# Attention's homes in SBUF moved, its first loads issued earlier

## The chip, the cores and the metric

The kernel runs on all eight cores of one Trainium2 chip. Two cores share one batch row of 8192 tokens: each takes every other block of 128 queries and builds the keys and values of the whole row for itself, so no data passes between cores. The metric is the device time of the slowest core, in microseconds. Over three runs the kernel before took 1841.1 us as a median (1840.13 to 1841.51).

## The reference

One decoder layer with two groups of attention heads side by side. A single projection of the normalised input gives both groups and a gate.

```python
h = rmsnorm(x, norm_gain[layer])
proj = h @ w_in[layer]
q_lat, kv_lat, k_rope, q_s, k_s, v_s, gate = jnp.split(proj, offs, axis=-1)
o_a = mla_group(q_lat, kv_lat, k_rope, ...)      # 8 heads, causal over the whole row
o_b = swa_group(q_s, k_s, v_s, ...)              # 8 heads, window of 128, sinks, position bias
y = jnp.concatenate([o_a, o_b], axis=-1) * jax.nn.silu(gate)
x = x + y @ w_out[layer]
return rmsnorm(x, final_norm)
```

Group A (MLA) works from a low-rank latent. A query of one head has 64 plain and 32 rotary numbers; a key has 64 numbers of its own head, made from the latent, and 32 rotary numbers that all heads share. Its attention is causal softmax over up to 8192 keys and makes up most of the work.

## The kernel before

The program has two stages, and each of the five engines has its own instruction list, joined by semaphores.

**Projection and window attention.** The row is cut into 16 tiles of 512 tokens, taken in eight steps `j` of two tiles. Even tiles hold the core's own queries, odd tiles the other tokens. `step_plan` writes one list of all work items, ordered by a due time, and every engine walks this list and emits what is its own. The names that matter here: `("h", n, kc)` is piece kc of the normalised tile n, made by DVE from `XT` into `HO` or `HX`; `("kv", n)`, `("kr", n)`, `("ks", n)`, `("vs", n)`, `("ql", j, i)`, `("qs", j, u)`, `("gate", j, gt)` are projections on PE; `("qh", j, h)` is the query of head h, which DVE multiplies by the rotary table into the ring `QST` (three tiles) and SP stores to `q_spill`, two heads at a time; the rotary keys go to `kr_spill`. For the window group `("sc", ...)` are scores, `ps` the product of exp and bias on POOL, `("pv", ...)` their product with the values, `yr`, `yq` and `y` the division and the gating; the product `y` (line 1144) on DVE ends a step, and SP then stores the whole tile `SG` to `g_spill`. The items `("b", k)` make the first 1024 keys and values of the first head pair. In `bank_plan` the eight banks of PSUM are handed to the items in order of this list.

**MLA attention.** 1152 slots follow, `k` from 0: four head pairs `p`, in each the eight query tiles `j`, two heads `hh`, and blocks of 256 keys. PE makes scores (line 832) from a query tile `QR` and a key tile `KT`, ACT takes exp into `PT` (line 981), POOL zeroes the upper triangle of diagonal blocks (line 1339), PE multiplies with the values `VP` (line 855), and DVE reads and divides. Fillers between slots make the keys and values of the next blocks and run the output projection.

**The place between them.** SBUF is laid out by hand. The attention tiles lie over tiles of the first stage: `KT` over the two input tiles `XT`, `VP` over `HX`, `SQ`, `WA` and the front of `W2`, `PT` over the rest of `W2` and the front of `WQ`, `QR` over the end of `WQ`, the whole ring `QST` and a part of `RS2`. A load into such a tile has to wait until its old content is dead, so the four query loads of `sync_prog` wait until the last query has been stored from `QST`. At the end of the plan SP therefore issues in one go, behind the last query store: the rotary keys into rows 64 to 127 of both `KT` (four loads of columns 0 to 1024, four of the rest), then four query tiles, and behind them the last `g_spill` store, which waits for the last `y`. POOL's list ends with a wait for both `g_spill` semaphores, the load of `WO` (line 1335), which lies over `HO` and `SG`, and then the triangle products in order of slots. The ones between the values (`vp1`, line 1309) are a memset of POOL inside the plan.

## Time and profile before

| What | Value |
|---|---|
| median of three runs | 1841.1 us (1840.13 to 1841.51) |
| the profiled execution | 1841.48 us, its span 1839.9 us |
| spans of the eight cores | 1832.9 to 1839.9 us |
| PE busy | 1605.7 us (87% of the span) |
| ACT busy | 1438.3 us (78%) |
| DVE busy | 946.1 us (51%) |
| POOL busy | 349.5 us (19%) |
| chain: PE, DVE, ACT, DMA | 65%, 10%, 9%, 6% |

The profiled execution is one run on the slowest core. PE and ACT are busy in most of the span, and the chain that ended last is mostly PE. The page cuts the span in 40 slices of 46 us; the fourteenth (598 to 644 us), where the first stage ends and attention begins, has a granted clock of 0.7 where its neighbours have 0.9, and PE is busy 4 tenths of it.

### The profile page before, as it was taken

Reading aid. Unit: us, or ns where it says so; the run is one execution under the profiler, and the core shown is the slowest. Engines: PE = TensorE matmul, PEld = TensorE weight load, DVE = VectorE, ACT = ScalarE, POOL = GpSimd, SP = SyncE. Lnnn points to the kernel's source line nnn. Section 1 sums busy time; section 2 is a strip of 40 time slices with the busy share of each in tenths; the row PEclk is TensorE's granted clock in tenths of the full one; section 3 lists DMA queues with packets and bytes.
Section 4 is the critical chain, followed back from the end, with each engine's and each line's share of the span. In section 5 each row is a group of like instructions: output and inputs, shape, how many; then the busy total and the mean of one; then the engine's idle time right before and its main releaser. Section 6 shows DMA issues by size and latency. Waiting matters only on the chain.

```text
span 1839.9 us, 28613 instructions; the slowest of 8 cores (1832.9 to 1839.9 us)
## 1 busy us (share of the span) xinstructions
PE 1605.7 (87%) x8389; PEld 699.6 (38%) x8544; DVE 946.1 (51%) x1243; ACT 1438.3 (78%) x1796; POOL 349.5 (19%) x450
## 2 busy tenths in 40 slices
PE   2689988888888499999889999989999989999995
PEld 0354333333333134443334444334444344444442
DVE  4546687777775563322354331264332286655546
ACT  3338767767756399999789999979999978989993
POOL 2013343443346311000021000011100011111000
PEclk9779999999999799999999999999999999999998
DMA  9730332241210641111112111112111202333223
GB/s 214 179 109 22 125 121 81 89 142 65 88 50 25 149 109 52 51 48 46 58 64 69 52 64 40 48 62 66 52 64 52 64 12 73 128 118 123 92 103 138
DMA packets 39844, 152.11 MB, mean 83 GB/s; under 512 B 5136, under 2 KB 5776, under 8 KB 36240
## 3 DMA queue, kind: packets, MB, share of 16 engines
q1 hardware_dynamic: 38688, 142.80, 23.7%
q0 software_dynamic: 1008, 7.47, 2.5%
q8 instruction: 77, 1.26, 0.3%
q14 instruction: 71, 0.58, 0.1%
HBM read 104.77 MB, written 52.95 MB: 86 GB/s over the span
## 4 chain that ended last, share of the span: by engine, by line
PE 65%; DVE 10%; ACT 9%; issue 7%; DMA 6%; POOL 2%; SPq 1%; DVEq 0%; another core or an unknown queue 0%; ACTq 0%; POOLq 0%
PE psx L832 22%; PE psx L855 21%; PE psx L698 9%; ACT pt L981 7%; PE psx L815 4%; DMA xt<-xt 2%; DMA g_spill<-sg 1%; PE psx L713 1%; DVE rc L1226 1%; PE psx L723 1%; DMA tab_spill<-sin 1%; DMA tabo<-tab_spill 1%; PE psx L743 1%; PE psx L754 1%; PE psx L780 1%
## 5 line engine op out<-in xcount | busy, mean ns | idle before, releaser
L981 ACT ACTIVATE pt<-psx 128x1024 bf16<-128x1024 f32 (+3 forms) x1152 | 1051.6, 951 | 130.7 <-PE psx L832 100.9
L832 PE MATMUL psx<-qr,kt 128*128 128x512 bf16 (+3 forms) x2261 | 637.7, 362 | 54.9 <-ACT pt L981 26.9
L855 PE MATMUL psx<-pt,vp 128*128 128x512 bf16 (+3 forms) x2253 | 646.7, 362 | 14.5 <-POOL pt L1339 9.9
L855 PEld LDWEIGHTS psx<-pt,vp 128*128 128x128 bf16 x2304 | 224.4, 97 | 280.5 <-issue 44.3
L832 PEld LDWEIGHTS psx<-qr,kt 128*128 128x128 bf16 x2304 | 191.0, 97 | 346.1 <-issue 250.8
L1339 POOL TENSOR_TENSOR pt<-pt,tri 128x128 bf16<-128x128 bf16 x256 | 116.1, 458 | 1057.1 <-ACT pt L981 1051.3
L1180 DVE TENSOR_TENSOR rr<-psx,xo 128x512 f32<-128x512 f32 x128 | 88.0, 690 | 284.1 <-PE psx L815 281.6
L1319 POOL TENSOR_TENSOR ps<-px,eb 128x512 bf16<-128x512 f32 x128 | 171.3, 1354 | 209.8 <-ACT px L950 202.9
L815 PE MATMUL psx<-wo,g 128*128 128x512 bf16 x501 | 187.5, 383 | 10.4 <-DVE rr L1180 4.9
L698 PE MATMUL psx<-ho,w3g 128*128 128x512 bf16 x492 | 120.4, 384 | 7.3 <-DVE t L1056 2.9
L1168 DVE CAST vp<-psx 128x512 bf16<-128x512 f32 x62 | 42.8, 691 | 150.6 <-PE psx L804 150.1
L1226 DVE RECIPROCAL rc<-rc 128x256 f32<-128x256 f32 x64 | 111.9, 1749 | 2.7 <-DVE ya L1219 0.5
L1218 DVE COPY rc<-psx 64x512 f32<-64x512 f32 x64 | 44.1, 688 | 122.5 <-PE psx L855 121.9
L1163 DVE CAST kt<-psx 64x512 bf16<-64x512 f32 x62 | 42.3, 682 | 111.9 <-PE psx L799 106.9
L698 PE MATMUL psx<-ho,w3q 128*128 128x512 bf16 x250 | 65.6, 408 | 19.5 <-DVE qst L1102 9.8
L950 ACT ACTIVATE px<-psx 128x512 f32<-128x512 f32 x128 | 70.7, 585 | 13.2 <-POOL ps L1319 10.2
L878 ACT ACTIVATE sq<-xt 128x1024 bf16<-128x1024 f32 x64 | 65.7, 1044 | 18.3 <-DMA xt<-xt 18.3
L936 ACT ACTIVATE gt<-psx 128x512 f32<-128x512 f32 x64 | 37.8, 591 | 51.4 <-PE psx L698 39.7
L698 PEld LDWEIGHTS psx<-ho,w3g 128*128 128x128 bf16 x512 | 49.3, 99 | 69.4 <-issue 16.5
L713 PE MATMUL psx<-sq,ones 128*128 128x512 bf16 x124 | 36.0, 437 | 42.7 <-POOL ti L1289 30.8
L815 PEld LDWEIGHTS psx<-wo,g 128*128 128x128 bf16 x512 | 49.9, 98 | 61.0 <-issue 14.5
L1037 DVE SCALAR_TENSOR_TENSOR hx<-xt,cpack,rs 128x512 bf16<-128x512 f32 x64 | 61.3, 1010 | 0.2
(121 smaller groups left out, 1432.0 us busy)
## 6 DMA issues: line engine op xcount, KB each, us to landing
xt<-xt SPq DMA_DIRECT2D x15, 2048.0 KB, 10.6
xo<-x_own SPq DMA_DIRECT2D x32, 512.0 KB, 4.4
r_spill<-rr SPq DMA_DIRECT2D x32, 512.0 KB, 2.9
xo<-r_spill SPq DMA_DIRECT2D x32, 512.0 KB, 3.6
out<-ob SPq DMA_DIRECT2D x32, 512.0 KB, 2.7
q_spill<-qst SPq DMA_DIRECT2D x32, 256.0 KB, 3.3
g_spill<-sg SPq DMA_DIRECT2D x8, 1024.0 KB, 3.9
qr<-q_spill SPq DMA_DIRECT2D x32, 256.0 KB, 3.6
```

What stands on the lines that cost most here:

```text
L698: m = e.matmul(bank_of(*en), lhsT=W[:, kc, lo:lo + 128], rhs=H[:, kc, :], start=(kc == 0), stop=(kc == NKC - 1))
L815: m = e.matmul(b, lhsT=G[g % 4][:, pc, i * 128:(i + 1) * 128], rhs=WO[:, kc, hf * 512:(hf + 1) * 512], start=(pc == 0), stop=(pc == 3))
L832: m = e.matmul(PSX[k % 2][:, t * 512:t * 512 + 512 - c0], lhsT=KT[hh][:, kb * 128:(kb + 1) * 128], rhs=QR[m_ % 4][:, hh, c0:512], start=Tr ...
L855: m = e.matmul(acc[:, c0:512], lhsT=VP[:, kb, hh:hh + 2, :], rhs=PT[k % 3][:, t, 0:512 - c0], start=(s == 0 and n == 0), stop=(s == 4 * j ...
L878: e.activation(out=SQ[:, 2 * i:2 * i + 2, :], in_=XT[n % 2][:, 2 * i:2 * i + 2, :], func=AF.Square).then_inc(s_sq, 1)
L950: e.activation(out=PX[c % 2][:], in_=bank_of(*en), func=AF.Exp).then_inc(free_sem(*en), 1)
L981: e.activation(out=PT[k % 3][:, :, 0:w], in_=PSX[k % 2][:].rearrange("p (a b) -> p a b", a=2)[:, :, 0:w], func=AF.Exp).then_inc(s_exp, 1)
L1037: e.scalar_tensor_tensor(out=H[:, kc, :], in0=XT[n % 2][:, kc, :], scalar=G1[:, kc:kc + 1], in1=RS[:], op0=ALU.mult, op1=ALU.mult).then_in ...
L1180: e.tensor_tensor(out=R[:, hf * 512:(hf + 1) * 512], in0=b, in1=XO[m % 2][:, hf * 512:(hf + 1) * 512], op=ALU.add).then_inc(s_fr[bk], 1)
L1226: e.reciprocal(out=RC[:, cl], in_=RC[:, cl]).then_inc(s_yn, 1)
L1319: e.tensor_tensor(out=PS[c % 6][:], in0=PX[c % 2][:], in1=EB[:, t, 4 * g:4 * g + 4, :].rearrange("p a b -> p (a b)"), op=ALU.mult).then_in ...
L1339: e.tensor_tensor(out=PT[k % 3][:, 0, 0:128], in0=PT[k % 3][:, 0, 0:128], in1=TRI[:], op=ALU.mult).then_inc(s_msk, 1)
```

## The change

Six edits, all about the place between the two stages.

1. The homes move. `QR` and `VP` (8 and 24 KB per partition) now lie over the two `XT` tiles, which die with the last h. `KT` lies over `HX`, `SQ`, `WA`, `W2`, `WQ` and the first half of `QST0`. `PT` lies over `KRS`, `SQ2` and `QN`.
2. SP issues the four query loads at the last `("h", 15, 7)`, after a wait for all h and for the query stores of the first four steps.
3. The rotary keys are loaded in three parts: columns 0 to 1024 and 1024 to 5120 behind the first query store of the last step, 5120 to 8192 behind the last one and after a wait for all query stores. A third semaphore, `kr_rest_loaded`, is waited for from `j = 5` on.
4. `vp1` is due 8 after the last `vs` and waits for h instead of the fills of four groups.
5. DVE no longer waits for the `g_spill` stores, all query stores and all h before attention.
6. DVE waits for all query stores at slot 16 instead.

```diff
@@ -148,7 +148,7 @@
                 put(done[("ss", 1)] + 8 + kc, "h", 1, kc)
             put(base0 + 30, "ind", 0), put(base0 + 60, "ind", 1)
         if final:
-            put(max(done[("vs", o)], done[("ql", j, 1)]) + 6, "vp1")
+            put(done[("vs", o)] + 8, "vp1")
         if a + 2 < NT:
             f1, f2, f3 = (0.28, 0.60, 0.74) if j == 0 else (0.10, 0.42, 0.40)
             for k in range(4):
@@ -308,6 +308,7 @@
         RS = ca.get("rs", [128, 512], F32)
         TABO = ca.get("tabo", [128, 512], F32)
         TABX = ca.get("tabx", [128, 512], F32)
+        pt_off = ca.p
         T2 = SB("t2", [32, 512], F32, ca.p)
         KRS = ca.get("krs", [64, 2, 512], BF16)[32:64]
         SQ2 = ca.get("sq2", [128, 2, 512], BF16)
@@ -333,10 +334,9 @@
 
 
         pa = Arena(A0, B0)
+        QR = [pa.get("qr%d" % i, [128, 2, 512], BF16) for i in range(4)]
+        VP = pa.get("vp", [128, S // 128, 3, 64], BF16)
         KT = [pa.get("kt%d" % i, [128, S], BF16) for i in range(2)]
-        VP = pa.get("vp", [128, S // 128, 3, 64], BF16)
-        PT = [pa.get("pt%d" % i, [128, 2, 512], BF16) for i in range(3)]
-        QR = [pa.get("qr%d" % i, [128, 2, 512], BF16) for i in range(4)]
 
         pb = Arena(B0, SBUF_END)
         YT = pb.get("yt", [128, 4, TO], BF16)
@@ -349,6 +349,7 @@
         JNK = pb.get("jnk", [128, 1024], BF16)
         RC = pb.get("rc", [128, 512], F32)
         YA = pb.get("ya", [128, 512], F32)
+        PT = [SB("pt%d" % i, [128, 2, 512], BF16, pt_off + 2048 * i) for i in range(3)]
 
 
         s_cin = sem("const_loaded")
@@ -393,7 +394,7 @@
         s_yq = sem("window_quotient_made")
         s_yg = sem("window_y_gated")
         s_gd = [sem("gated%d_stored" % i) for i in range(2)]
-        s_krl = [sem("kr_first_loaded"), sem("kr_rest_loaded")]
+        s_krl = [sem("kr_first_loaded"), sem("kr_middle_loaded"), sem("kr_rest_loaded")]
         s_vp1 = sem("vp_ones_made")
         s_ql = [sem("q%d_loaded" % i) for i in range(4)]
         s_gl = [sem("g%d_loaded" % i) for i in range(4)]
@@ -557,6 +558,7 @@
             q.wait_ge(s_ff[b], n + 1)
 
         NOB = 4 * NSL
+        kr_parts = ((0, 1024), (1024, min(S, 5120)), (min(S, 5120), S))
 
         def sync_prog(e):
             q = Eng(e)
@@ -597,6 +599,12 @@
                     n = en[1] + 2
                     q.wait_ge(s_h, hidx[en] + 1)
                     e.dma_start(out=XT[n % 2][:].rearrange("p k t -> p (k t)"), in_=xt_in[n]).then_inc(s_x[n % 2], 16)
+                elif k == "h" and en[2] == 7 and en[1] == NT - 1:
+
+                    q.wait_ge(s_h, 8 * NT)
+                    wait_q_stored(q, 4 * min(4, NSL - 2))
+                    for m in range(min(4, NSL - 2)):
+                        e.dma_start(out=QR[m][:], in_=q_dram[m, :, 0:2, :]).then_inc(s_ql[m], 16)
                 elif k == "kr":
                     n = en[1]
                     q.wait_ge(s_kr, n + 1)
@@ -609,24 +617,26 @@
                         q.wait_ge(free_sem("qh", j, h), freed("qh", j, h))
                     m = 4 * j + hp
                     e.dma_start(out=q_dram[j, :, 2 * hp:2 * hp + 2, :], in_=QST[m % 3][:]).then_inc(s_qd[m % 3], 16)
-                    if hp < 3:
-                        continue
                     if j + 1 < NSL:
-                        load_table(2 * j + 2)
-                    else:
-
-                        q.wait_ge(s_h, 8 * NT)
-                        for i in range(2):
-                            q.wait_ge(s_krd[i], 16 * NSL)
-                        for part, (lo, hi) in enumerate(((0, 1024), (1024, S))):
+                        if hp == 3:
+                            load_table(2 * j + 2)
+                    elif hp in (0, 3):
+
+                        if hp == 0:
+                            for i in range(2):
+                                q.wait_ge(s_krd[i], 16 * NSL)
+                            q.wait_ge(s_fill, max(filled(*en_) for en_ in (("ks", NT - 1), ("vs", NT - 1), ("ss", NT - 1), ("ql", NSL - 1, 1))))
+                        else:
+                            wait_q_stored(q, 4 * NSL)
+                        for part in ((0, 1) if hp == 0 else (2,)):
+                            lo, hi = kr_parts[part]
                             for i in range(2):
                                 for r in range(2):
-                                    e.dma_start(out=KT[i][64 + 32 * r:96 + 32 * r, lo:hi], in_=kr_dram[:, lo:hi]).then_inc(s_krl[part], 16)
-                        wait_q_stored(q, 4 * NSL)
-                        q.wait_ge(s_fill, filled("ks", NT - 1))
-                        q.wait_ge(s_fill, filled("vs", NT - 1))
-                        for m in range(min(4, NSL)):
-                            e.dma_start(out=QR[m][:], in_=q_dram[m, :, 0:2, :]).then_inc(s_ql[m], 16)
+                                    if lo < hi:
+                                        e.dma_start(out=KT[i][64 + 32 * r:96 + 32 * r, lo:hi], in_=kr_dram[:, lo:hi]).then_inc(s_krl[part], 16)
+                        if hp == 3:
+                            for m in range(NSL - 2, min(4, NSL)):
+                                e.dma_start(out=QR[m][:], in_=q_dram[m, :, 0:2, :]).then_inc(s_ql[m], 16)
                 elif k == "y" and en[2] == 3:
                     j = en[1]
                     q.wait_ge(s_yg, 4 * (j + 1))
@@ -825,7 +835,7 @@
                     for b in (2 * k, 2 * k + 1):
                         q.wait_ge(s_free[b], uses[b])
                 q.wait_ge(s_ql[m_ % 4], 16 * (m_ // 4 + 1))
-                q.wait_ge(s_krl[0 if j == 0 else 1], 64)
+                q.wait_ge(s_krl[0 if j == 0 else 1 if j < 5 else 2], 64)
                 blocks, diag = slot_blocks(k)
                 for t, (kb, c0) in enumerate(blocks):
                     wait_built(q, p, kb)
@@ -1145,10 +1155,6 @@
 
 
             q.wait_ge(s_fill, NG)
-            for i in range(2):
-                q.wait_ge(s_gd[i], 16 * (NSL // 2))
-            wait_q_stored(q, 4 * NSL)
-            q.wait_ge(s_h, 8 * NT)
 
             def read_filler(en):
                 split = en[0] in ("op", "os")
@@ -1229,6 +1235,8 @@
 
             for k in range(NS):
                 p, j, hh, s = slots[k]
+                if k == 16:
+                    wait_q_stored(q, 4 * NSL)
                 if k in gy_at:
                     gate_y(gy_at[k], slice(0, 4) if gy_at[k] < NSL - 1 else slice(0, 3), 0, 512)
                 if s == 4 * j + 3:
@@ -1305,7 +1313,7 @@
             for en in plan:
                 if en[0] == "vp1":
 
-                    q.wait_ge(s_fill, max(filled("vs", NT - 1), filled("ks", NT - 1), filled("ss", NT - 1), filled("ql", NSL - 1, 1)))
+                    q.wait_ge(s_h, 8 * NT)
                     e.memset(VP[:, :, 1, :], 1.0).then_inc(s_vp1, 1)
                     q.wait_ge(s_vp1, 1)
                     e.tensor_scalar(out=VP[:, 4, 1, :], in0=ONES[:, 0:64], scalar1=VALID, scalar2=None, op0=ALU.mult).then_inc(s_vp1, 1)
```

SP, in the last but one step, before: the four query stores `q_spill` of that step in a row, then the two loads of the rotary table, the key store and the window store.

```order
L611 DMA q_spill<-qst_19_61 128x1024
L611 DMA q_spill<-qst_20_62 128x1024
L611 DMA q_spill<-qst_21_63 128x1024
L611 DMA q_spill<-qst_19_61 128x1024
L579 DMA tabo_93<-tab_spill 32x512
L580 DMA tabo_93<-tab_spill 32x512
L603 DMA kr_spill<-krs_96 32x512
L634 DMA g_spill<-sg_28_70 128x4096
```

The same place after:

```order
L619 DMA q_spill<-qst_19_61 128x1024
L619 DMA q_spill<-qst_20_62 128x1024
L607 DMA qr_77_119<-q_spill 128x1024
L607 DMA qr_78_120<-q_spill 128x1024
L607 DMA qr_79_121<-q_spill 128x1024
L607 DMA qr_80_122<-q_spill 128x1024
L619 DMA q_spill<-qst_21_63 128x1024
L619 DMA q_spill<-qst_19_61 128x1024
L581 DMA tabo_93<-tab_spill 32x512
L582 DMA tabo_93<-tab_spill 32x512
```

The four query loads now stand between the second and the third query store, ahead of the table loads.

SP at the end of the last step, before: the last two query stores, the keys in two parts, the queries, the last window store.

```order
L611 DMA q_spill<-qst_19_61 128x1024
L611 DMA q_spill<-qst_20_62 128x1024
L624 DMA kt_77_119<-kr_spill 32x1024 x2
L624 DMA kt_78_120<-kr_spill 32x1024 x2
L624 DMA kt_77_119<-kr_spill 32x7168 x2
L624 DMA kt_78_120<-kr_spill 32x7168 x2
L629 DMA qr_83_125<-q_spill 128x1024
L629 DMA qr_84_126<-q_spill 128x1024
L629 DMA qr_85_127<-q_spill 128x1024
L629 DMA qr_86_128<-q_spill 128x1024
L634 DMA g_spill<-sg_28_70 128x4096
```

The same place after, from the first query store of the step on:

```order
L619 DMA q_spill<-qst_20_62 128x1024
L636 DMA kt_82_124<-kr_spill 32x1024 x2
L636 DMA kt_83_125<-kr_spill 32x1024 x2
L636 DMA kt_82_124<-kr_spill 32x4096 x2
L636 DMA kt_83_125<-kr_spill 32x4096 x2
L619 DMA q_spill<-qst_21_63 128x1024
L619 DMA q_spill<-qst_19_61 128x1024
L619 DMA q_spill<-qst_20_62 128x1024
L636 DMA kt_82_124<-kr_spill 32x3072 x2
L636 DMA kt_83_125<-kr_spill 32x3072 x2
L644 DMA g_spill<-sg_28_70 128x4096
```

The first eight key copies stand ahead of three query stores, and only four smaller key copies stand between the last query store and the window store.

POOL in the last step, before: `ps` and `ys` are the window group's products, `vp` the memset and the small product behind it.

```order
L1328 TENSOR_TENSOR ys_89<-yv_49_91,rcs_72_114 128x512
L1319 TENSOR_TENSOR ps_42_84<-px_38_80,eb_79 128x512
L1319 TENSOR_TENSOR ps_43_85<-px_39_81,eb_79 128x512
L1328 TENSOR_TENSOR ys_89<-yv_48_90,rcs_44_86 128x512
L1319 TENSOR_TENSOR ps_73_115<-px_38_80,eb_79 128x512
L1319 TENSOR_TENSOR ps_74_116<-px_39_81,eb_79 128x512
L1328 TENSOR_TENSOR ys_89<-yv_49_91,rcs_72_114 128x512
L1319 TENSOR_TENSOR ps_40_82<-px_38_80,eb_79 128x512
L1319 TENSOR_TENSOR ps_41_83<-px_39_81,eb_79 128x512
L1309 MEMSET vp_121 128x64x64
L1311 TENSOR_SCALAR vp_121<-ones_50,cpack_43 128x64
L1319 TENSOR_TENSOR ps_42_84<-px_38_80,eb_79 128x512
```

The same place after:

```order
L1327 TENSOR_TENSOR ps_40_82<-px_38_80,eb_79 128x512
L1327 TENSOR_TENSOR ps_41_83<-px_39_81,eb_79 128x512
L1336 TENSOR_TENSOR ys_89<-yv_49_91,rcs_72_114 128x512
L1317 MEMSET vp_123 128x64x64
L1319 TENSOR_SCALAR vp_123<-ones_50,cpack_43 128x64
L1327 TENSOR_TENSOR ps_42_84<-px_38_80,eb_79 128x512
L1327 TENSOR_TENSOR ps_43_85<-px_39_81,eb_79 128x512
L1336 TENSOR_TENSOR ys_89<-yv_48_90,rcs_44_86 128x512
L1327 TENSOR_TENSOR ps_73_115<-px_38_80,eb_79 128x512
L1327 TENSOR_TENSOR ps_74_116<-px_39_81,eb_79 128x512
L1336 TENSOR_TENSOR ys_89<-yv_49_91,rcs_72_114 128x512
L1327 TENSOR_TENSOR ps_40_82<-px_38_80,eb_79 128x512
```

The memset moved up by eight rows, from behind two `ps` to directly behind a `ys`.

## Rows read from the trace of the kernel before

**Rows 1.** The waits between 560 and 645 us: who waited for whom, total, times, longest.

```profile
PE psx L832 <- DMA qr<-q_spill: 19.0, 1, 19.0
...
POOL wo L1335 <- DMA g_spill<-sg: 13.4, 1, 13.4
```

**Rows 2.** The chain that ended last, 580 to 650 us: start, length, what.

```profile
587.07 3.46 POOL vp L1309
...
591.12 2.49 POOL ps L1319 x2
...
622.13 0.44 DVE sg L1144
...
622.68 11.89 DMA g_spill<-sg
...
635.42 0.10 POOL wo L1335
...
636.07 0.45 POOL pt L1339
...
636.65 0.58 PE psx L855
```

**Rows 3.** The same chain one stage earlier, 520 to 560 us.

```profile
542.47 3.87 DMA g_spill<-sg
```

**Rows 4.** The timeline of SP, 500 to 700 us: start, length, instruction, count.

```profile
533.72 0.42 SPq L579 DMA_DIRECT2D tabo<-tab_spill  x1
...
598.14 15.19 SPq L611 DMA_DIRECT2D q_spill<-qst  x4
613.52 3.99 SPq L624 DMA_DIRECT2D kt<-kr_spill  x8
```

**Rows 5.** Engines by stretch; last three columns: granted clock, DMA share, GB/s.

```profile
616.00:618.00 2.00, 0.00 (x0) 0.00 (x0) 1.96 (x4) 0.00 (x0) 0.00 (x0) 0.50 0.72 66
...
620.00:622.00 2.00, 0.00 (x0) 0.00 (x0) 0.18 (x1) 0.44 (x1) 1.23 (x1) 0.50 1.16 237
...
642.00:644.00 2.00, 2.00 (x14) 1.10 (x13) 1.63 (x4) 1.05 (x3) 0.85 (x2) 0.95 1.23 168
```

**Rows 6.** DMA issues of 595 to 645 us: count, KB each, us to landing.

```profile
kt<-kr_spill SPq DMA_DIRECT2D x4, 448.0 KB, 10.3
...
q_spill<-qst SPq DMA_DIRECT2D x4, 256.0 KB, 2.4
```

**Rows 7.** The timeline of POOL, 566 to 592 us; in brackets idle before, releaser.

```profile
569.19 2.68 POOL L1319 TENSOR_TENSOR ps<-px,eb 128x512 bf16<-128x512 f32 x2
575.39 1.27 POOL L1328 TENSOR_TENSOR ys<-yv,rcs 128x512 bf16<-128x512 f32 x1 [3.52 <-ACT rcs L956]
...
590.69 0.46 POOL L1311 TENSOR_SCALAR vp<-ones,cpack 128x64 bf16<-128x64 bf16 x1 [0.18 <-POOL vp L1309]
```

**Rows 8.** The timeline of PE, 568 to 600 us.

```profile
572.33 1.89 PE L698 MATMUL psx<-ho,w3q 128*128 128x512 bf16 x8 [1.03 <-DVE yv L1137]
...
575.78 0.59 PE L764 MATMUL psx<-ps,vs 128*128 128x512 bf16 x2
...
593.21 0.59 PE L754 MATMUL psx<-qs,ks 64*128 64x512 bf16 x2 [1.50 <-ACT px L950]
594.54 1.01 PE L743 MATMUL psx<-qn,wq 128*128 128x512 bf16 x2 [0.74 <-ACT px L950]
```

**Rows 9.** The timeline of DVE, 520 to 570 us.

```profile
522.54 4.76 DVE L1037 SCALAR_TENSOR_TENSOR hx<-xt,cpack,rs 128x512 bf16<-128x512 f32 x4
...
536.89 0.69 DVE L1055 TENSOR_TENSOR tabx<-psx,tabo 32x512 f32<-32x512 f32 x1 [1.59 <-DMA tabo<-tab_spill]
...
569.34 1.41 DVE L1144 TENSOR_TENSOR sg<-sg,ys 128x512 bf16<-128x512 bf16 x1 [3.25 <-POOL ys L1328]
```

**Rows 10.** Two DVE lines, whole span: duration min/median/max in ns.

```profile
L1135 DVE TENSOR_TENSOR rcs<-psx,esk x64: 683/688/695, 144.7 to 618.3; 64x512 f32<-64x512 f32 x64
...
L1144 DVE TENSOR_TENSOR sg<-sg,ys x32: 418/781/1499, 161.2 to 622.1; 128x512 bf16<-128x512 bf16 x32
```

## The prediction

> **What bounds the kernel now.** I read the page first (which engine is busy and where the span has holes), then the chain that ended last between 580 and 650 us, the waits of that stretch, and the timelines of the engines named there. Before 610 us the kernel projects, after 640 us it attends, and in both stretches the chain is made of engine work. Between them lies a hole: PE does nothing for 19.0 us, and the table of waits puts them down to the load of the queries, `qr<-q_spill` [rows 1]. That row alone would mislead. The chain [rows 2] does not run through the query loads. It runs through the last window store: the last `y` product on DVE (622.13), the store `g_spill<-sg` (issued 622.68, 11.89 us), POOL's issue of the `wo` load (635.42), POOL's first triangle product (636.07), and only then PE's second matmul of slot 0 (636.65). POOL waits 13.4 us for that store [rows 1], because `pool_prog` waits for both `gated` stores before it loads WO over their tiles, and the triangle products stand behind that load in program order. So PE's first scores may come as early as they like: slot 0 ends when the store has landed, plus 636.65 - 634.57 = 2.1 us.
>
> The same store takes 3.87 us one stage earlier, when nothing else is in the queue [rows 3]. The last one stands behind eight key loads issued from 613.52 [rows 4] and four query loads behind these, all on SP's one queue. Those key loads write 32 partitions each and move slowly: 66 GB/s in 616 to 618 us and 237 in 620 to 622, with the DMA engines 0.72 and 1.16 busy [rows 5].
>
> A second place on the chain is POOL's memset of VP: 3.46 us at 587.07, the next `ps` product only at 591.12 [rows 2].
>
> **The change, part by part.**
>
> *The hand-off.* The four query loads leave the queue there: they are issued when the last h piece is made, some 90 us earlier. Of the keys' 2048 KB (four copies of 32 rows x 8192 bf16), 1280 KB (parts one and two) are issued behind the first query store of the last stage, at about 598.5, and only 4 x 192 KB = 768 KB behind the last. That last store is issued at about 613.3 (598.14 + 15.19, [rows 4]) and lands 2.4 us later [rows 6], so the 768 KB start at about 615.7. At 237 GB/s they need 3.3 us and are gone at 619; at 66 GB/s they need 11.9 and end at 627.6. The window store comes at 622.68, so it meets an empty queue if the keys move at over 768 / 7 = 110 GB/s. The store then takes between 3.87 us (empty queue) and 11.89 (as now). I take 4.5, the empty queue and 0.6 for a tail of the keys: gain 11.89 - 4.5 = 7.4 us, with 0 and 8.0 as its ends. What is late next is still this store: the scores of slots 0 and 1 need only what DVE reads ahead of that last `y`, so they and their exps are done within some 3 us of it, and then all wait for the triangle product.
>
> *The clock there.* PE restarts at 1.2 GHz; the granted clock is 0.95 in 642 to 644 us, 0.50 in 620 to 622 [rows 5], so PE works for some 5.6 us at the lower level after 636.65. PE is idle about as long after the change, so I leave this as it is, with 1 us either way.
>
> *The memset's old place.* POOL loses 3.46 + 0.46 us (the second instruction is in [rows 7]) between the `ps` products at 587.07 and 591.12. The `ps` of 591.12 then starts when its `px` is ready, about 587.8, that is 3.3 us earlier. PE follows less far, because its own work lasts until 591.7 anyway. What can go on PE is its two waits for `px`, 1.50 us at 593.21 and 0.74 at 594.54 [rows 8], together 2.2. PE does not run the two score matmuls between them quicker than at half clock, so I take 1.9. From there PE, then ACT, then DVE up to the last `y` are busy end to end, so the 1.9 us carry to 622.13. Ends: 0.8 (half clock lasts as long as before, through the next gate projection) and 2.2.
>
> *The memset's new place.* In the plan it now stands behind `yq 6 1` and ahead of two `ps`, on POOL from 569.2 instead of the `ps` of 569.19 [rows 7]. The memset waits for h only, made by 527.3 [rows 9], so it does not wait. Queued behind it are those two `ps`, then `ys` at 575.39, which had 3.52 us of idle time before it. The second `ps` ends at 569.2 + 4.05 + 2.5 = 575.8 instead of 571.9, and `pv` on PE, which begins at 575.78 [rows 8], wants both: by this alone nothing to 0.3 us is lost. The dispute is DVE. The `y` product at 569.34 takes 1.41 us beside a POOL product [rows 9]; the same line takes 0.42 at its shortest [rows 10]: it waits out POOL's running instruction. PE waits 1.03 us at 572.33 for a `yv` that stands behind that `y` on DVE [rows 8]. Two ends, then. If `y` waits out the memset too, it ends at 572.7 + 0.4 = 573.1 instead of 570.75, and PE's 572.33 moves by 2.3 us: a loss of 2.3. If it does not wait, it ends at 569.8, PE's 1.03 us of waiting go, and the `pv` behind the two late `ps` takes most of it back: a gain of 0.2. The nearest row taken literally, DVE beside a POOL instruction, says the loss. But line 1135 beside the same POOL products never varies (683 to 695 ns, [rows 10]); it too writes SBUF, and it differs in having one SBUF input where the held line has two. So what is shared is a way in, and the memset has no input in its row (`vp<-`). I take the gain of 0.2 and keep both ends.
>
> The Trainium skill (SBUF — State Buffer, section "Who interferes with whom") says the same in general: a VectorE instruction with two SBUF inputs is held by a GpSimd instruction that reads SBUF, not by one that only writes it. By that rule this term is -0.2 us, by the literal row +2.3; no run here yet shows a memset beside line 1144.
>
> *The early query loads.* SP waits for the last h (527.3) and issues four loads of 256 KB, about 2 us of SP. Behind them are the query stores of stage 6, which have a ring of three tiles and nobody waiting, and at 533.72 the `tabo` load [rows 4]. DVE already waits 1.59 us for that one at 536.89 [rows 9]. A megabyte takes the window store 3.87 us, so the queries are in by about 533: nothing is lost. At worst `tabo`, 3.2 us from issue to DVE's start now, takes twice that, and 3.2 us are lost.
>
> *Costed at nothing.* The key loads of parts one and two share the queue with query stores whose readers are far off; the waits that DVE drops at the start of attention end in idle time; the new wait at k = 16, the third key semaphore (used from j = 5 on) and the moved homes wait for transfers some 10 us or more old. The `wo`, gate and residual loads follow the store as before and keep their distance to their readers.
>
> **The sum.** 7.4 + 1.9 + 0.2 = 9.5 us. The profiled execution took 1841.48 us (its span is 1839.9), 0.4 above the median of 1841.1. So 1832.0 against its own time and **1831.6 us** as a median. From there to the end the chain is PE and ACT work that nothing fixes in time, so I expect the whole of it at the end.
>
> **Rivals.**
> - *The `y` product is held by the memset* (loss of 2.3 instead of a gain of 0.2): 1831.6 + 2.5 = 1834.1. For it: every long `y` stands beside a POOL instruction. Against it: the one-input lines.
> - *The store stays slow* because the last key part still fills the queue (66 GB/s, [rows 5]) or because the store has its own reason: hand-off gain 0, or no more than 1, the rest stays: 1841.1 - 2.1 = 1839.0. Against it: 3.87 us in [rows 3].
> - *Slower: the last query store holds SP up.* It now stands behind 1280 KB of slow key loads; SP waits for it before the last key part, and the window store stands behind both in SP's order. If it lands after 10.3 us, as a 448 KB key load does [rows 6], SP is free at 613.3 + 10.3 + 2.0 (half of the 3.99 for eight issues) = 625.6 instead of 622.68, and with the store again at 11.89 it lands at 637.5 instead of 634.57: 2.9 us slower, about 1844.0. It begins to decide when the last query store lands more than 7 us after its issue. Against it: the early keys have some 15 us to clear.
>
> **How the numbers follow.** Forecast 0.62, held `y` 0.20, slow store 0.10, slower 0.05, and 0.03 for the clock coming back much sooner or later. The forecast's own range goes from 8.0 + 2.2 + 0.2 and 1 us of clock (1829.7) to a hand-off gain of 5.5 and 0.8 at the old place (1834.6). With the held `y` and a slow tail of the keys above, and some room below, the range is 1828 to 1837. A measurement of this kernel can tell about 0.2% from no change, which is 3.7 us: faster is below 1837.4, slower above 1844.8. Faster 0.84 (forecast, held `y`, the clock's share), same 0.12 (the slow store and most of the mild end of the slower case), slower 0.04.
>
> **What would show it.** Right: the last `g_spill` lands in 4 to 5 us, the chain still goes through it and POOL's first triangle product, PE's first scores start near 618 and then wait about 7 us for POOL; the memset is off the chain, and `y` beside it takes 0.42. Wrong: a last `g_spill` of over 8 us; a `y` of about 3.9 at 569; `tabo` later than 538 with DVE waiting; or the hole moved to another wait after 640.

## The result and the profile after

The changed kernel takes 1829.7 us (1828.6 to 1830.4), the kernel before 1841.3 us in the same comparison; the ratio is 0.9934, with a 95% interval of 0.9922 to 0.9946. The gain is 11.6 us; 9.5 were forecast (1831.6, range 1828 to 1837). In some executions of either kernel the cores of one die are granted a lower clock and the time is longer; the times of all runs are medians without these, and the rows of e5, whose profiled execution is one of them, are of core 0, where the clock is not lowered.

The profiled execution took 1829.22 us, with a span of 1827.7 us on its slowest core. The lines named here moved by 8 or 10: scores are line 842 (832 before), the value matmul 865 (855), `y` 1154 (1144), the memset 1317 (1309), the `wo` load 1343 (1335), the triangle product 1347 (1339).

The chain that ended last, 520 to 650 us of the changed kernel (start, length, what), answers to [rows 2, 3]:

```profile
540.94 3.86 DMA g_spill<-sg
...
617.75 0.44 DVE sg L1154
618.30 4.53 DMA g_spill<-sg
...
623.67 0.10 POOL wo L1343
...
624.32 0.46 POOL pt L1347
...
624.91 0.59 PE psx L865
```

The chain runs through the same places in the same order; the memset is gone from it. The last store takes 4.53 us instead of 11.89. From its landing to PE's second matmul it is 624.91 - 622.83 = 2.1 us, as before. Read both chains from an earlier store on, 540.94 here and 542.47 in [rows 3]; the 1.53 us between them lie within the spread of the cores. This store is two steps ahead of the last one, not one: another, at 584.48 here and 586.08 before, stands between them. Of the moved work only the early query loads stand ahead of it. The last store is issued 77.4 us behind it instead of 80.2, and PE's second matmul comes 84.0 us behind it instead of 94.2.

The waits of 560 to 645 us (engine and line, what it waited for: total, times, longest) answer to [rows 1]:

```profile
PE psx L842 <- DVE yv L1147: 8.3, 1, 8.3
...
POOL wo L1343 <- DMA g_spill<-sg: 6.0, 1, 6.0
...
PE psx L865 <- POOL pt L1347: 5.5, 1, 5.5
```

PE's 19 us on the query loads are gone. It now waits 8.3 us for DVE's last reads, makes the first scores, and waits another 5.5 us for the triangle product. That product stands behind the `wo` load on POOL, and POOL waits for the store. SP's timeline and the DMA issues of 590 to 640 us (count, KB each, us to landing) answer to [rows 4, 6]:

```profile
525.99 1.74 SPq L607 DMA_DIRECT2D qr<-q_spill  x4
...
594.58 3.58 SPq L636 DMA_DIRECT2D kt<-kr_spill  x8
600.53 8.40 SPq L619 DMA_DIRECT2D q_spill<-qst  x3
611.00 1.71 SPq L636 DMA_DIRECT2D kt<-kr_spill  x4
618.30 0.34 SPq L644 DMA_DIRECT2D g_spill<-sg  x1
```

```profile
q_spill<-qst SPq DMA_DIRECT2D x4, 256.0 KB, 3.0
kt<-kr_spill SPq DMA_DIRECT2D x4, 256.0 KB, 5.0
g_spill<-sg SPq DMA_DIRECT2D x1, 1024.0 KB, 4.5
...
kt<-kr_spill SPq DMA_DIRECT2D x4, 192.0 KB, 3.9
```

The last key part is issued by 612.7 and lands 3.9 us after its issue, so the queue is empty when the store comes at 618.30. The memset at its new place, in the timelines of POOL, DVE and PE (busy time; in brackets the idle time before and what ended it), answers to [rows 7 to 9]:

```profile
567.63 3.52 POOL L1317 MEMSET vp<- 128x4096 bf16 x1
```

```profile
567.80 0.42 DVE L1154 TENSOR_TENSOR sg<-sg,ys 128x512 bf16<-128x512 bf16 x1 [3.26 <-POOL ys L1336]
```

```profile
569.81 1.89 PE L708 MATMUL psx<-ho,w3q 128*128 128x512 bf16 x8
571.54 1.89 PE L708 MATMUL psx<-ho,w3g 128*128 128x512 bf16 x7
573.26 0.38 PE L774 MATMUL psx<-ps,vs 128*128 128x512 bf16 x1
574.39 0.38 PE L774 MATMUL psx<-ps,vs 128*128 128x512 bf16 x1 [0.75 <-POOL ps L1327]
```

The `y` product runs beside the memset at its shortest, 0.42 us. PE's 1.03 us of waiting before the eight `w3q` matmuls is gone, and 0.75 us of it come back as a wait for the second `ps`, which now ends late.

One thing was not foreseen. These windows show the 12 us around the memset's old place, in two halves (busy time of PE, PEld, DVE, ACT, POOL; then granted clock, DMA share, GB/s), first of the kernel before:

```profile
586.50:592.50 6.00, 4.00 (x10) 1.36 (x11) 3.54 (x6) 1.64 (x5) 5.82 (x5) 0.72 0.43 176
592.50:598.50 6.00, 4.55 (x13) 1.38 (x14) 2.49 (x5) 5.10 (x10) 5.05 (x5) 0.72 0.00 0
```

and of the changed kernel:

```profile
584.90:590.90 6.00, 5.01 (x11) 1.54 (x13) 2.98 (x6) 3.69 (x7) 5.16 (x5) 0.51 0.43 176
590.90:596.90 6.00, 6.00 (x25) 2.04 (x24) 5.45 (x9) 4.62 (x9) 4.51 (x5) 0.92 0.25 74
```

Before, the granted clock is low in both halves, and PE has holes in the second (4.55 us busy of 6). After, it is low in the first half (0.51) and nearly full in the second (0.92), through which PE is busy without a hole. In the same second stretch of the other cores (50 to 56 us behind the earlier store of each) the granted clock is 0.50 to 0.72 on all eight cores before, and 0.92 to 1.00 on all eight after.

The core shown after is an exception in one thing: its first half is lower than before (0.51 against 0.72), so that the mean of the 12 us is 0.72 in both. On the other seven cores of the changed kernel the first half is granted 0.72 as well, and there about half of the time at the low clock within these 12 us is gone.

### The profile page after: what moved, and what is told of

It is laid out like the page before. It is cut to its first block, busy times and chain, and to the rows that moved or that the text cites. A ratio compares the mean times of both kernels' runs of the same rounds, so it can differ in the third digit from the quotient of the medians.

```text
span 1827.7 us, 28618 instructions; the slowest of 8 cores (1818.7 to 1827.7 us)
## 1 busy us (share of the span) xinstructions
PE 1608.2 (88%) x8389; PEld 701.0 (38%) x8544; DVE 944.3 (52%) x1243; ACT 1439.0 (79%) x1796; POOL 350.6 (19%) x450
## 4 chain that ended last, share of the span: by engine, by line
PE 65%; DVE 11%; ACT 8%; issue 7%; DMA 6%; POOL 2%; SPq 1%; DVEq 0%; another core or an unknown queue 0%; ACTq 0%; POOLq 0%
PE psx L842 22%; PE psx L865 21%; PE psx L708 9%; ACT pt L991 7%; PE psx L825 5%; DMA xt<-xt 2%; DMA tab_spill<-sin 1%; DVE rc L1232 1%; PE psx L723 1%; PE psx L733 1%; PE psx L753 1%; DMA tabo<-tab_spill 1%; DMA g_spill<-sg 1%; PE psx L764 1%; PE psx L790 1%
```

## The experiments

Times are medians; the ratio is to the kernel before, run on the same chip, with its 95% interval. The runs are from three chips, on which the kernel before takes 1840.7 (e0, e1, e2, e4), 1841.0 (e3, e5, e6, e7) and 1840.0 us (e8, e9). "Store to store" is the time from the issue of the earlier store (540.94 above) to that of the last one, in SP's timeline, as the median of the eight cores: 80.3 us before, 76.9 after.

| Run | us | lowest and highest | ratio |
|---|---|---|---|
| e0, changed kernel again | 1829.0 | 1828.1 to 1830.3 | 0.9935 [0.9921, 0.9949] |
| e1, memset at its old due time | 1832.1 | 1831.3 to 1833.5 | 0.9953 [0.9940, 0.9966] |
| e2, `wo` behind one store group | 1824.2 | 1823.6 to 1825.2 | 0.9910 [0.9897, 0.9923] |
| e3, the same edit in the kernel before | 1845.2 | 1844.4 to 1846.8 | 1.0024 [1.0014, 1.0033] |
| e4, memset turned into a copy | 1832.9 | 1830.5 to 1833.4 | 0.9954 [0.9941, 0.9967] |
| e5, all keys behind the last query store | 1832.9 | 1832.4 to 1834.7 | 0.9958 [0.9942, 0.9974] |
| e6, query loads back behind the keys | 1828.8 | 1828.0 to 1830.5 | 0.9934 [0.9921, 0.9947] |
| e7, e2 and the first keys' copies on ACT | 1821.4 | 1820.7 to 1821.7 | 0.9892 [0.9878, 0.9906] |
| e8, DVE's old wait put back | 1828.8 | 1828.6 to 1831.1 | 0.9941 [0.9922, 0.9961] |
| e9, e2 with DVE's old wait | 1838.5 | 1838.0 to 1839.5 | 0.9989 [0.9979, 1.0000] |

### What the changed kernel's time is made of: e0 and e1

> The changed kernel again, so that its parts below have it beside them on one chip. Expected: 11 to 12 us under the kernel before (1829 to 1831 us), the last window store landing in 3.9 to 4.7 us, and the y product beside the memset at 0.42 us.

Measured 1829.0: the changed kernel's time stands. The last store lands in 3.9 to 4.5 us over the cores, and `y` takes 0.42 or 0.43 us on all eight, as expected. e0 is the base of the comparisons below.

e1 undoes the memset's move alone:

```diff
-            put(done[("vs", o)] + 8, "vp1")
+            put(max(done[("vs", o)], done[("ql", j, 1)]) + 6, "vp1")
```

> The changed kernel with the memset of VP due where it was before; all else as changed. Theory: the memset's old place held POOL's ps products back 3.5 us and thereby made PE's clock fall a second time (0.60 in 594 to 596 us of the kernel before), so this loses 2.4 to 3 us against the changed kernel (about 1832.5) and the granted clock falls twice between 584 and 598 again. Rival, as priced in the prediction: only PE's waits for px count, 1.9 us (about 1831.5), with one low stretch. Second rival: DVE sets the end of the stage whatever POOL does, and nothing is lost (1829.7).

Measured 1832.1, 3.1 us more than e0 (3.3 by the ratios), and its fastest run is slower than e0's slowest: a little over the theory's 2.4 to 3, and well over the 1.9 that PE's waits alone were priced at. Store to store is 81.3 us, as long as before or longer, while the last store still lands in 4.22 us on the slowest core. So the two parts of the change are separate: the memset's move is worth a good 3 us, the hand-off most of the rest of the 11.6. The two halves around the old place in e1:

```profile
585.00:591.00 6.00, 3.40 (x9) 1.25 (x10) 4.45 (x6) 3.14 (x6) 5.82 (x4) 0.76 0.43 176
591.00:597.00 6.00, 3.90 (x11) 1.07 (x9) 2.07 (x3) 3.60 (x7) 5.18 (x5) 0.78 0.00 0
```

The second low stretch is back with the memset. On the eight cores of e1 the second stretch is granted 0.50 to 0.78, on those of e0 0.92 to 1.00. Nothing else differs between the two kernels, so the memset's pause brings the second low stretch.

How much of the price is waiting and how much is the clock can be read on all eight cores. Take the stretch from the end of PE's last `sq` product (583.27 in the kernel before, line 734) to the start of its last eight gate matmuls (598.89 there, line 698), which holds the same matmuls in every kernel:

| Medians of eight cores, us | before | changed | e0 | e1 |
|---|---|---|---|---|
| length of the stretch | 15.7 | 12.1 | 12.1 | 15.7 |
| PE idle in it | 5.2 | 3.0 | 3.1 | 5.1 |
| PE busy in it | 10.6 | 9.0 | 9.0 | 10.6 |
| from its end to the issue of the last store | 23.8 | 24.1 | 24.1 | 23.8 |

Of the 3.6 us, 2.1 are PE's waits and 1.6 are the same matmuls at a higher clock; 0.3 are lost again before the store. On the core of the changed kernel shown above, with its longer first low stretch, it takes 12.9 us against 15.6 on the core shown of the kernel before, and 2.4 of that gain are waiting.

### Does the instruction beside `y` have to read SBUF: e4

The memset at its new place becomes a copy of the ones tile: the same instants, the same output, but POOL now reads SBUF.

```diff
-                    e.memset(VP[:, :, 1, :], 1.0)...
+                    e.tensor_copy(out=VP[:, :, 1, :], in_=ONES[:, 0:64]...to_broadcast([128, S // 128, 64]))...
```

> The changed kernel with the memset of VP replaced by a copy of the ones tile on POOL, at the same place: the same bytes written, but read from SBUF. Theory (a DVE instruction with two SBUF inputs waits for a POOL instruction that reads SBUF, not for one that only writes): the y product behind it takes 3.5 us or more instead of 0.42, PE's wait at that place grows by over 2 us, and the time is 2 to 3 us over the changed kernel (about 1832), plus what a copy takes longer than the memset's 3.5 us. Rival (what is written, or its length, decides): y stays at 0.42 and the time at the changed kernel's.

Measured 1832.9, 3.9 us more than e0. POOL, DVE and PE of e4, one row each:

```profile
569.83 3.60 POOL L1317 COPY vp<-ones 128x4096 bf16<-128x4096 bf16 x1
```

```profile
569.99 3.72 DVE L1154 TENSOR_TENSOR sg<-sg,ys 128x512 bf16<-128x512 bf16 x1 [3.27 <-POOL ys L1336]
```

```profile
575.29 3.18 PE L708 MATMUL psx<-ho,w3q 128*128 128x512 bf16 x8 [3.34 <-DVE yv L1147]
```

The same `y` takes 3.72 us instead of 0.42: it waits for the copy (to 573.43) and then runs. The memset of almost the same length (3.52) does not hold it. It is so on all eight cores of each run. This is the rule of the Trainium skill (SBUF — State Buffer, section "Who interferes with whom"), that a VectorE instruction with two SBUF inputs is held by a GpSimd instruction that reads SBUF and not by one that only writes; the trace agrees, 3.72 against 0.42 us. The price is above the expected 2 to 3 because PE, having waited 3.34 us, runs the next eight matmuls in 3.18 us instead of 1.89: the granted clock is 0.63 and 0.51 in 574 to 578 us, where the changed kernel has 1.00.

### What stands ahead of the last store: e5 and e6

e5 leaves the early query loads and puts all twelve key loads behind the last query store, so that two megabytes of keys stand ahead of the window store again (the waits in front of the loads move along and are left out here):

```diff
-                    elif hp in (0, 3):
+                    elif hp == 3:
...
-                        for part in ((0, 1) if hp == 0 else (2,)):
+                        for part in (0, 1, 2):
```

> The changed kernel with all three parts of the rotary keys behind the last query store again; the queries stay early. Theory: the gain at the hand-off is the length of what stands ahead of the last store in SP's queue. 2048 KB of keys move at about 150 GB/s (the last 768 KB took 5.4 us from 611.0 in the changed kernel), so they end near 622.5 and the store, issued at 618.3, lands near 626 instead of 622.8: 3 us over the changed kernel (about 1832.5). Rival: only the query loads slowed the store, then the time stays at the changed kernel's (1829.5).

Measured 1832.9, 3.9 us more than e0. SP's timeline and the DMA issues of e5, on core 0:

```profile
601.41 5.59 SPq L636 DMA_DIRECT2D kt<-kr_spill  x12
610.56 0.34 SPq L644 DMA_DIRECT2D g_spill<-sg  x1
```

```profile
g_spill<-sg SPq DMA_DIRECT2D x1, 1024.0 KB, 7.5
```

The store takes 7.5 us here, and POOL waits 9.0 us for it instead of 6.0. In the median of the eight cores it takes 7.6 us instead of 3.9, which is about the loss in time. The store has no slowness of its own: its length follows what is still in the queue ahead of it, 3.91 us with nothing (changed kernel), 7.59 with the keys (e5), 11.65 with the keys and the queries (before).

e6 does the reverse, with the keys split as changed and the four query loads issued behind the last part:

```diff
-                    wait_q_stored(q, 4 * min(4, NSL - 2))
-                    for m in range(min(4, NSL - 2)):
-                        e.dma_start(out=QR[m][:], in_=q_dram[m, :, 0:2, :])...
...
-                            for m in range(NSL - 2, min(4, NSL)):
+                            for m in range(4):
```

> The changed kernel with the four query loads behind the last part of the keys again; the keys stay in three parts. Theory: 1 MB of queries behind 768 KB of keys is in by about 619.5, so the store is held up by about 1 us and the scores start near 619 instead of 616, still ahead of the triangle product: 0.5 to 1.5 us over the changed kernel (about 1830.5). Rival: the 19 us of waiting that the table of waits puts down to the query loads were theirs, then most of the gain goes, 6 us or more over the changed kernel (1836).

Measured 1828.8, the same as e0: neither theory's loss is there. The waits of e6 (its lines are 3 lower):

```profile
PE psx L839 <- DMA qr<-q_spill: 11.6, 1, 11.6
...
POOL wo L1340 <- DMA g_spill<-sg: 7.0, 1, 7.0
```

PE waits 11.6 us for the query loads, the largest wait in the table that a DMA ends, and it costs nothing, because the triangle product comes later still. The store is 0.7 us slower here in the median (4.2 to 5.5 us over the cores), which is too little for the time to show. The early query loads, the edit with the most visible row of before [rows 1], are worth nothing that can be measured once the keys are loaded in parts. With all keys at the end it is different: the store takes 4.1 us longer with the four query loads behind the keys (11.65 before) than without them (7.59 in e5).

### The next wait: e2, e3 and e9, e8

POOL waits for both groups of window stores. WO's home reaches over the first `SG` tile and ends where the second, which the last store reads, begins; so e2 waits for the first group alone:

```diff
-            for i in range(2):
-                q.wait_ge(s_gd[i], 16 * (NSL // 2))
+            q.wait_ge(s_gd[0], 16 * (NSL // 2))
```

> The changed kernel, but POOL waits only for the window stores that read the tile WO is laid over (SG0, stored one step earlier), not for the last one. Theory: the last store gates attention only through POOL's order (WO load, then the triangle products), so the first triangle product comes right after the first exp, PE's second matmul of slot 0 moves from 624.9 to about 619.4 us, and the whole comes out 5 to 6 us under the changed kernel (about 1824). Rival: the WO load of 2 MB now runs beside the store and the first loads, or PE and ACT are bound there by something else (the low clock, DVE's last reads): gain under 2 us.

Measured 1824.2, 4.8 us less than e0. POOL's timeline and the DMA issues of e2:

```profile
617.96 0.63 POOL L1342 DMA_DIRECT2D wo<-wo  x1
618.78 0.42 POOL L1346 TENSOR_TENSOR pt<-pt,tri 128x128 bf16<-128x128 bf16 x1 [0.18 <-ACT pt L991]
```

```profile
wo<-wo POOLq DMA_DIRECT2D x1, 2048.0 KB, 17.7
g_spill<-sg SPq DMA_DIRECT2D x1, 1024.0 KB, 17.5
```

The triangle product now waits for its exp alone. The store runs beside the `wo` load and takes 17.5 us, and nobody on the chain asks for it. PE's 8.8 us for DVE's last reads are what is left of the hole, in PE's timeline:

```profile
616.49 1.65 PE L842 MATMUL psx<-qr,kt 128*128 128x512 bf16 x4 [8.77 <-DVE yv L1147]
```

e3 makes the same edit in the kernel before:

> The kernel before with one line of the changed order of waits only: POOL waits for the window stores that read SG0, not for the last one, ahead of the WO load. Theory: in the kernel before two waits ended close to each other, the last store (triangle product at 636.1) and the query loads (scores at 630.7, exp to about 632.9). Without the first the second decides, PE's second matmul of slot 0 comes at about 633.4 instead of 636.65, and the gain is about 3 us (1838), or less, since the WO load now runs beside the query loads. Rival: the store alone was the gate, then the gain is the 8 us and more that the faster store gave (1832 or less). Second rival: the query loads alone were the gate, as the table of waits says, then nothing changes (1841).

Measured 1845.2, 4.2 us slower than the kernel before on its chip, where 3 us faster was expected. DVE's and PE's timelines of e3:

```profile
644.39 0.68 DVE L1163 CAST kt<-psx 64x512 bf16<-64x512 f32 x1 [22.33 <-DMA g_spill<-sg]
```

```profile
632.75 1.65 PE L832 MATMUL psx<-qr,kt 128*128 128x512 bf16 x4 [21.52 <-DMA qr<-q_spill]
...
645.93 0.59 PE L799 MATMUL psx<-kvn,wkv 128*128 128x512 bf16 x1 [4.63 <-DVE kt L1164]
```

Two things are in these rows. The query loads share the DMA engines with the `wo` load now, and PE's scores do not begin before 632.75; the expectation had named this, without a price. What it had left out is that the kernel before has DVE's wait for both store groups in front of attention: the store lands 21.8 us after its issue, DVE stands for it, and PE stops 4.63 us for DVE's copy of the first filler. In the medians of the eight cores PE's second matmul does come earlier, 92.8 us behind the earlier store instead of 94.2, but the tenth exp of attention ends 15.3 us behind that matmul instead of 8.6.

e9 puts that wait alone back into e2, and e8 into the changed kernel:

```diff
             q.wait_ge(s_fill, NG)
+            for i in range(2):
+                q.wait_ge(s_gd[i], 16 * (NSL // 2))
```

> The changed kernel with the WO load behind the first group of gated stores only (the version that took 1824.2 us), and DVE's old wait for both groups put back. Theory: the WO load stretches the last store to some 17.5 us, issued about 618.7, so it lands near 636.2, and DVE's first filler copy, at 621.46 in the version without this wait, then comes at about 636.7. PE goes on for some 4 us behind the first filler's matmul (621.06), as it did in the kernel before with the early WO load, stops near 625 and resumes 1.5 us behind DVE's copy, near 638.3: a hole of about 13 us, so about 1837 us, slower than the changed kernel by 8. Rival: the kernel before lost its 4 us with the early WO load to the late query loads alone, and DVE's wait costs nothing here: about 1824.2.

Measured 1838.5, 14.3 more than e2. DVE's and PE's timelines of e9:

```profile
638.41 0.68 DVE L1171 CAST kt<-psx 64x512 bf16<-64x512 f32 x1 [18.57 <-DMA g_spill<-sg]
```

```profile
639.94 0.59 PE L809 MATMUL psx<-kvn,wkv 128*128 128x512 bf16 x1 [13.98 <-DVE kt L1172]
```

PE stands for 14 us, as the theory said (13), and the time follows almost in full. So DVE's wait is enough to make the early `wo` load lose. On the core of e3 shown above the late queries hide all but 4.63 us of it.

> The changed kernel with one thing put back: before DVE's first read in attention, the wait for both groups of gated stores. Theory: it ends in idle time. In the changed kernel's trace the last store lands at 622.8 and DVE's next work, the first filler's copy, comes at 626.88 after 8.7 us of idle time that PE's filler ends. So the same time as the changed kernel, about 1829.0 us (0 to 0.5 more). Rival: the dropped wait is part of the gain, 1830.5 or more.

Measured 1828.8, and an interval that holds e0's ratio (by the ratios it would be 1.1 us more). DVE's timeline of e8:

```profile
626.61 0.68 DVE L1171 CAST kt<-psx 64x512 bf16<-64x512 f32 x1 [8.44 <-PE psx L809]
```

With the store in after 4.3 us, PE's filler ends DVE's idle time, not the store, and the tenth exp ends 8.5 us behind PE's second matmul, as in e0 (medians of the cores). The dropped wait is worth nothing that can be told in the changed kernel and 14 us in e2.

### A version that beats both: e7

e7 is e2 with the six copies of the first 1024 keys and values (the `b` items) moved from DVE to ACT, which in e2 is idle for 6.2 us there (the `-` line is DVE's, the `+` line ACT's; one copy of the six, cut):

```diff
-                        e.tensor_copy(out=KT[0][0:64, ...], in_=bank_of(*en)[0:64, :])
+                        e.activation(out=KT[0][0:64, ...], in_=bank_of(*en)[0:64, :], func=AF.Copy)
```

> The changed kernel with POOL waiting only for the stores that read SG0, and in addition the first 1024 keys and values copied from PSUM by ACT instead of DVE. Theory: with the store out of the way the next wait is PE's 8.8 us for DVE's last row-sum read, and DVE is busy there end to end, six of its copies (4.1 us) being for the first keys, while ACT sits idle; without them the scores start about 4 us sooner and the time falls by 3 to 4 us more (about 1820.5). Rival: ACT's chain of the window division or the last key part is next, gain under 1.5 us.

Measured 1821.4, 2.8 us less than e2 and 7.6 less than e0. PE's timeline of e7:

```profile
611.41 1.65 PE L842 MATMUL psx<-qr,kt 128*128 128x512 bf16 x4 [4.86 <-ACT vp L936]
```

PE waits 4.86 us for ACT's copies where it waited 8.8 for DVE's reads: 3.9 us less, of which about one does not reach the end. Most of that is seen at once: the tenth exp ends 8.6 us behind PE's second matmul instead of 8.0 (medians of the cores), where the granted clock stays at its lower level for 4.8 us behind that matmul instead of 1.5.

## Why the prediction was right, and where it was not

**The hand-off, 7.4 us.** Measured 11.89 - 4.53 = 7.4 on the slowest cores, and 11.65 - 3.91 = 7.7 in the medians of the eight. The place was right too: still the store, then POOL's triangle product, then PE, whose first scores start at 616.12 and then wait 5.5 us (forecast: near 618, and some 7). One reason in it was wrong. The 0.6 us above an empty queue were meant for a tail of the keys, and there was none, since the last part had landed before the store was issued. The last store takes 3.9 us on five cores and 4.5 to 4.7 on three, the slowest among them; why 4.5 there stays open. That the forecast's 4.5 meets the slowest core is luck.

**The memset's old place, 1.9 us.** This is the term that was mis-sized. The table under e1 puts it at 3.3 us (3.6 less the 0.3 lost again), and undoing the move costs 3.1 to 3.3: beyond the upper end of 2.2. The waits themselves were sized right: 2.1 us of waiting are gone. The forecast counted PE's two waits [rows 8] as all that could go and took the half clock behind them as given. It also placed that half clock wrongly, at the two score matmuls between the waits. The rows of the kernel before show the full clock there and the low one behind the second wait:

```profile
592.00:594.00 2.00, 0.59 (x2) 0.18 (x2) 1.20 (x2) 0.91 (x2) 2.00 (x3) 1.00 0.00 0
594.00:596.00 2.00, 1.46 (x4) 0.66 (x5) 0.28 (x1) 1.82 (x4) 2.00 (x2) 0.60 0.00 0
596.00:598.00 2.00, 2.00 (x5) 0.28 (x3) 1.05 (x2) 1.91 (x5) 1.05 (x2) 0.54 0.00 0
```

This low clock from 594 to 598 is the second low stretch, of the pause's own making by e1. It goes with the pause, and PE does the same matmuls in 1.6 us less. The place was right; the bound left out that a wait can cost more than its own length.

**The memset's new place, 0.2 us gained.** The dispute about `y` is settled: 0.42 us beside the memset, so no hold. The `ql` matmuls that start at 576.21 in the kernel before start at 574.61, 1.6 us earlier, of which 1.53 were there already, so about 0.1 is gained. e4 shows the rival case with the memset made to read: it costs 3.9 us, where the rival had 2.5. It missed PE's clock in the same way.

**The early query loads, nothing lost.** `qr` is issued at 525.99 in 1.74 us of SP. On the slowest core the `tabo` load lands in 2.4 to 2.7 us, and DVE waits 1.8 us for it where it waited 1.6; over the eight cores DVE's wait is 1.6 to 2.7 us where it was 1.6 to 1.8, so up to 1 us was lost there. It does not reach the end: by e6 the time is the same without the early loads. So nothing is gained by them either; the prediction had said that the row of 19.0 us would mislead.

**Costed at nothing.** By e8 DVE's dropped wait is worth 0 to 1 us here, as forecast. e9 shows the price if its cover goes, which the prediction did not give: 14 us once the store takes 15 to 18. Of the other terms under this heading nothing shows as a wait: between 640 and 1000 us no engine on the slowest core waits for a load.

**The clock behind the hole.** It was left as it is, with 1 us either way. After 624.91 the windows show 0.50, then 0.65 in 628 to 630, then 1.00:

```profile
628.00:630.00 2.00, 2.00 (x15) 1.35 (x14) 1.24 (x3) 1.81 (x3) 0.63 (x2) 0.65 1.03 172
630.00:632.00 2.00, 1.99 (x14) 0.97 (x13) 1.97 (x4) 1.16 (x3) 1.04 (x3) 1.00 1.07 145
```

A mean of 0.65 puts the return at about 629.4, 4.5 us behind the restart instead of 5.6; in the medians of the eight cores it is 3.3 instead of 4.0. An estimate from the two levels is 0.5 us of PE work gained on these two cores. The two-hundredth exp ends 193.4 us behind PE's second matmul there instead of 193.8, and 193.2 instead of 193.5 in the medians: 0.3 to 0.4. Why the clock returns earlier no run tests.

**The sum.** In the medians of the eight cores 7.7 + 3.3 + 0.1 + 0.3 = 11.4, against 11.6 measured and 9.5 forecast. The time is set by the slowest core, so this sum is a check and no proof. Most of the difference to the forecast is the clock, in its second low stretch (1.6) and its earlier return (0.3); 0.3 more are in the hand-off.

**The rivals.** The held `y` did not occur (0.42 us). The slow store did not either; e5 shows that it is a matter of degree. SP was not held up: the query stores land in 3.0 us, and SP has issued the last keys by 612.7, 5.6 us ahead of the window store.

## What to carry to other kernels

Follow the chain and not the largest wait: here 11.6 us of waiting for the query loads cost nothing, while a store behind other loads on one queue cost 7.4. Price a pause of PE by the clock behind it too: a memset of 3.5 us on another engine cost 2.1 us of PE's waiting and, by a second stretch at the half clock, 1.6 us more of PE's work. Before a load is started earlier, list every engine that waits for a transfer it will slow: the same edit gained 4.8 us with one wait gone, and with that wait in place it lost 4 us (kernel before) and 9.5 us (changed kernel).

## What the runs showed of the hardware

- A 1 MB store on SP's queue takes 3.9 us alone, and over the cores 15.1 to 18.3 us (e2, e9) beside POOL's 2 MB load, which itself takes 15.5 to 18.4 us there; with the key and query loads ahead of it as well it takes 20.5 to 22.3 us (e3). Running on another queue did not keep the two apart.
- POOL's memset of 128 x 4096 (3.52 us) leaves DVE's two-input product at 0.42 us; a copy of the same size (3.60 us) holds it to 3.72 us. Both hold on all eight cores.
- With the memset at its old place the six us behind it (50 to 56 us behind the earlier store) are granted 0.50 to 0.78 on all sixteen cores of the kernel before and e1; with it moved they are granted 0.92 to 1.00 on all sixteen of the changed kernel and e0.
